# Moving the branch around the last sums of a mixture-of-experts layer

### What is the reference?

```
e_top, e_idx = lax.top_k(e_prob, TOP_K_EXPERTS)             # two experts for each token
for g in range(N_EXPERT_GROUPS):
    h1 = jnp.einsum('td,edf->tef', x2, w1[g])
    h3 = jnp.einsum('td,edf->tef', x2, w3[g])
    hh = jax.nn.silu(h1) * h3 * combine[:, g, :, None]
    y = y + jnp.einsum('tef,efd->td', hh, w2[g])
h = h + y                                                   # x + attention part + experts
```

### What does the change do?

On TensorE and VectorE, the order of two branches is exchanged: the one for `fullest > CAP` now stands ahead of the one for `fullest < CAP + 1`. On TensorE the adds of the last two experts, and their down projection, leave the branch and are run in both cases; only the identity products stay in it. The overflow branch gets one more round of adds and a semaphore, `left_used`, that SyncE awaits in its own overflow branch. VectorE's loop of first results and sums is written another way.

```diff
 # SyncE, in its overflow branch
             with sp.If(fullest > CAP):
                 sp.wait_ge(y_ev, EXPERTS)
+                sp.wait_ge(left_used, 1)
 # VectorE
-            with dve.If(fullest < CAP + 1):
-                step = Chain(dve, chain_y)
-                for i in range(2):
-                    first_result(i, step)
-                for i in range(NT):
-                    if i in (1, 2):
-                        first_result(i + 1, step)
-                    dve.wait_ge(sum_done, i + 1)
-                    for dh in range(2):
-                        half = h2[:, i, 512 * dh:512 * (dh + 1)]
-                        tt(half, half, ps[SUM_BANKS[i][dh]][:, :], ALU.add).then_inc(yf_ok, 1)
             with dve.If(fullest > CAP):
                 dve.wait_ge(left_lo, LEFT)
...
+            with dve.If(fullest < CAP + 1):
+                step = Chain(dve, chain_y)
+                first_result(0, step)
+                for i in range(NT):
+                    if i < NT - 1:
+                        first_result(i + 1, step)
+                    dve.wait_ge(sum_done, i + 1)
+                    for dh in range(2):
+                        half = h2[:, i, 512 * dh:512 * (dh + 1)]
+                        tt(half, half, ps[SUM_BANKS[i][dh]][:, :], ALU.add).then_inc(yf_ok, 1)
 # TensorE
-            with pe.If(fullest < CAP + 1):
-                pe.wait_ge(put_ok, 1)
-                pe.wait_ge(left_lo, 1)
+            pe.wait_ge(put_ok, 1)
+            pe.wait_ge(left_lo, 1)
...
+            for i in range(NT):
+                for dh in range(2):
+                    if (i, dh) != (3, 1):
+                        add_left(1, 1, i, dh)
+            with pe.If(fullest > CAP):
                 for i in range(NT):
                     for dh in range(2):
-                        if (i, dh) != (3, 1):
-                            add_left(1, 1, i, dh)
-                for i in range(NT):
-                    pe.wait_ge(ld_y[i][1], 16)
-                    for dh in range(2):
-                        last = mm(ps[SUM_BANKS[i][dh]][:, :], ident, yfin[:, i, 1, 512 * dh:512 * (dh + 1)],
-                                  start=False, stop=True)
-                    last.then_inc(sum_done, 1)
-
-            with pe.If(fullest > CAP):
-                down_left(1)
+                        ins = add_left(1, 1, i, dh, last=True)
+                ins.then_inc(left_used, 1)
                 with pe.Fori(1, BLOCKS) as blk:
...
+            with pe.If(fullest < CAP + 1):
+                for i in range(NT):
+                    pe.wait_ge(ld_y[i][1], 16)
+                    for dh in range(2):
+                        last = mm(ps[SUM_BANKS[i][dh]][:, :], ident, yfin[:, i, 1, 512 * dh:512 * (dh + 1)],
+                                  start=False, stop=True)
+                    last.then_inc(sum_done, 1)
```

More of the change, by code:

```diff
@@ L392, in program @@
     chain_y = sem("chain_y")
+    left_used = sem("left_used")
     st_zero, put_ok = sem("st_zero"), sem("put_ok")
@@ L1704, in down_left, with add_left @@
                 last.then_inc(dn_done, 1)
-            def add_left(s, n, i, dh, first=False):
+            def add_left(s, n, i, dh, first=False, last=False):
                 rows = slice(CAP * dh, CAP * (dh + 1))
                 return mm(ps[SUM_BANKS[i][dh]][:, :], put[s][rows, P * i:P * (i + 1)], yl[s][n][rows, :],
-                          start=first, stop=False)
+                          start=first, stop=last)
             down_left(0)
             up_products(1, 1, EXPERTS - 1, 16 * LOADS[1])
-            with pe.If(fullest < CAP + 1):
-                pe.wait_ge(put_ok, 1)
-                pe.wait_ge(left_lo, 1)
-                free = [(i, dh) for i in range(NT) for dh in range(2) if SUM_BANKS[i][dh] not in (3, 5, 7)]
-                for n in range(2):
-                    for i, dh in free:
-                        add_left(0, n, i, dh, first=n == 0)
-                down_left(1)
[L1722 to L1731, removed]
@@ new lines, in _ @@
+            pe.wait_ge(put_ok, 1)
+            pe.wait_ge(left_lo, 1)
+            free = [(i, dh) for i in range(NT) for dh in range(2) if SUM_BANKS[i][dh] not in (3, 5, 7)]
+            for n in range(2):
+                for i, dh in free:
+                    add_left(0, n, i, dh, first=n == 0)
+            down_left(1)
+            for i, dh in ((2, 1), (3, 0)):
+                for n in range(2):
+                    add_left(0, n, i, dh, first=n == 0)
+            pe.wait_ge(left_hi, LEFT)
@@ L1732, in _ @@
+            for i, dh in free + [(2, 1), (3, 0)]:
+                add_left(1, 0, i, dh)
+            pe.wait_ge(left_lo, LEFT)
+            for s in range(LEFT):
+                for n in range(2):
+                    add_left(s, n, 3, 1, first=s == 0 and n == 0)
+            for i in range(NT):
[3 more added lines that the diff above has]
+            with pe.If(fullest > CAP):
                 for i in range(NT):
```

### Where does the old version spend its time?

How to read it: one execution, slowest core, us unless ns; L and a number is a source line. 1 busy time by engine, 2 the same in 40 slices (tenths; PEclk the granted TensorE clock), 3 DMA queues, 4 the chain that set the end, 5 groups by cost and what they waited for, 6 DMA issues and landing times.

```text
span 669.4 us, 9481 instructions
## 1 busy us (share of the span) xinstructions
PE 601.6 (90%) x3448; PEld 409.1 (61%) x3448; DVE 264.2 (39%) x579; ACT 211.1 (32%) x387; POOL 91.3 (14%) x145
## 2 busy tenths in 40 slices
PE   2699999999999999999999975999999978878885
PEld 1685888876767676778888653555545534444442
DVE  3623334266665666677733562111111111110116
ACT  4531432404444444364422540222222211111110
POOL 3100000000000000000000012233333322222200
PEclk9999999999999999999999985999999988999999
DMA  7792640012423255112389495999999999999956
GB/s 249 201 250 81 190 203 0 1 37 40 83 61 95 63 95 188 63 58 68 125 314 405 141 367 220 363 407 406 405 409 407 407 407 407 408 408 407 403 227 264
DMA packets 61662, 156.19 MB, mean 233 GB/s; under 512 B 10805, under 2 KB 23605, under 8 KB 61633
## 3 DMA queue, kind: packets, MB, share of 16 engines
q1 hardware_dynamic: 56096, 145.49, 59.8%
q0 software_dynamic: 4960, 8.23, 3.3%
q10 hardware_dynamic: 576, 2.10, 0.8%
HBM read 147.56 MB, written 16.27 MB: 245 GB/s over the span
## 4 chain that ended last, share of the span: by engine, by line
PE 65%; DMA 20%; DVE 5%; issue 4%; ACT 3%; SPq 2%; POOL 1%; POOLq 0%; DVEq 0%; ACTq 0%
PE ps L1362 39%; DMA w<-in_w 10%; DMA xg<-hn_rows,ixg 8%; PE ps L1648 5%; PE ps L1678 4%; PE ps L1535 3%; PE ps L1463 2%; PE ps L1479 2%; PE ps L1631 2%; DMA xin<-in_x 1%; SPq L498 1%; PE ps L1418 1%; ACT probs L782 1%; PE ps L1709 1%; PE ps L1446 1%
## 5 line engine op out<-in xcount | busy, mean ns | idle before, releaser
L1648 PE MATMUL ps<-w,xT 128*64 128x256 f32 x1024 | 125.6, 396 | 20.9 <-DMA w<-in_w 19.5
L1648 PEld LDWEIGHTS ps<-w,xT 128*64 128x64 f32 x1024 | 76.4, 141 | 75.6 <-issue 35.5
L1294 DVE SCALAR_TENSOR_TENSOR hh<-ps,gcol,ex 128x128 f32<-128x128 f32 x32 | 11.2, 351 | 145.3 <-ACT ex L912 145.3
L1678 PE MATMUL ps<-w2s,hhT 128*64 128x512 f32 x240 | 59.3, 615 | 0.0
L908 ACT ACTIVATE xT<-ps 128x512 f32<-128x512 f32 x32 | 19.1, 597 | 119.3 <-PE ps L1631 119.3
L608 POOL DMA_INDIRECT xg<-hn_rows,ixg x32 | 33.6, 1051 | 25.4 <-POOL ixg L605 25.4
L1631 PE MATMUL ps<-cst,xg 128*128 128x128 f32 x128 | 24.8, 323 | 11.1 <-DMA xg<-hn_rows,ixg 11.1
L621 POOL DMA_INDIRECT y_rows<-ye,ixs x30 | 30.8, 1026 | 25.2 <-POOL ixs L618 23.1
L1297 DVE COPY hhT<-ps 128x128 f32<-128x128 f32 x32 | 9.3, 291 | 60.6 <-PE ps L1668 59.4
L923 ACT ACTIVATE ye<-ps 128x512 f32<-128x512 f32 x30 | 17.9, 597 | 40.4 <-PE ps L1678 40.4
L782 ACT ACTIVATE probs<-sc,nmx 128x144 f32<-128x144 f32 (+3 forms) x32 | 18.1, 568 | 36.1 <-DVE nmx L1077 36.1
(11 more groups left out here) (293 smaller groups left out, 1169.8 us busy)
## 6 DMA issues: line engine op xcount, KB each, us to landing
w<-in_w SPq DMA_DIRECT2D x128, 512.0 KB, 15.7
w2s<-in_w SPq DMA_DIRECT2D x32, 1024.0 KB, 18.1
land_b<-in_w_in SPq DMA_DIRECT2D x4, 2048.0 KB, 18.8
land_s<-in_w_in SPq DMA_DIRECT2D x8, 1024.0 KB, 10.4
y_rows<-zero_rows SPq DMA_DIRECT2D x8, 512.0 KB, 7.0
land_e<-in_w_out SPq DMA_DIRECT2D x2, 2048.0 KB, 9.0
yfin<-y_rows SPq DMA_DIRECT2D x8, 512.0 KB, 6.8
nfb<-nf_rows SPq DMA_DIRECT2D x4, 528.0 KB, 4.5
```

The source lines that it names most:

```text
L1648: last = mm(ps[2 + b][CAP * fh:CAP * (fh + 1), 0:2 * P].rearrange("p (w f) -> p w f", w=2), held, w13[s][:, :, h, k:k + P], start=c == 0 a ...
L1678: last = mm(ps[6 + b][CAP * dh:CAP * (dh + 1), :], hhT[b][:, CAP * j:CAP * (j + 1)], w2s[s][:, j, 512 * dh:512 * (dh + 1)], start=j == 0, ...
```

### What were the times without the change?

| what | value |
|---|---|
| median of three runs | 671.3 us |
| the profiled execution | 671.3 us, span 669.4 us |
| instructions | 9481 |
| mean granted clock | 0.971 |
| PE busy | 601.6 us (90%) |
| DVE busy | 264.2 us (39%) |
| DMA, mean over the span | 233 GB/s |

### What did the forecast say?

The stretch was taken as bound first by TensorE, then by VectorE, with no arithmetic removed. Of 0 to 2.1 us of exposed code fetch it took 1.5 us: 671.3 + 1.5 = 672.8 us, range 668.5 to 677.5.

### Faster or slower?

Slower: a run takes 0.76% more time than it did.

The changed kernel takes 677.28 us (median of 13 runs, 674.71 to 681.78), against 672.51 us for the kernel before (median of 13 runs on the same chips). The ratio is 1.0076, 95% interval [1.0052, 1.0100] (it isn't the quotient of the two medians, which is 1.0071): slower by 0.0076 x 672.5 = 5.1 us. The profiled execution took 677.01 us, its span is 675.1 us, and the mean granted clock is 0.968.

The account below looks back on a forecast made before the run.

Parts of the forecast that it names:

- nothing else changes on this route: TensorE and VectorE: same arithmetic in the same order; only the place of the skipped block is new.
- VectorE's skip: VectorE between 653.41 and 653.74: skips the overflow block in the middle, about 0 to 2.1 us exposed.
- 1.11 us to spare: VectorE, after adding two first results by 656.22: its wait for the first finished sum, which can hide a fetch.
- the size of the exposed fetch: TensorE between last add and first identity product, and VectorE: 0 to 2.1 us exposed, not added up; 1.5 us taken.
- the bound of the fetch: Code behind the skip, if it must be fetched: 3.2 us, the shortest landing in this stretch.
- 1.5 us of queued adds: TensorE from 653.80 to 655.31: adds already queued, behind which the fetch can hide.
- its rival case: Fetch queues behind eight result loads, two trips of 6.8 us: 12.1 us exposed, about 683 us; slower by over 1%: 0.11.
- a skip at the end costs nothing: End of VectorE's old code: stores land later than any skip under 4 us, so no gain; faster by over 1%: 0.04.

### Why was the prediction wrong, step by step?

**The main cause.** Moving the long overflow code in between made TensorE skip it in the middle of the last sums. By all that the runs show, the code behind the skip has to be fetched: TensorE idles 4.46 us, its granted clock falls to 0.50 (1.2 GHz) meanwhile, and the first of four sums takes 3.79 us instead of 1.93. Some 1.5 us come back at the end. The result is 677.28 us against 672.51, slower by 5.1 us, ratio 1.0076 [1.0052, 1.0100]; with TensorE's order of before put back and VectorE's new order kept, the ratio was 1.0017 [0.9990, 1.0045], and with only eight products skipped in the middle it was 1.0017 [0.9993, 1.0042].

The prediction said 672.8 us, 1.5 us above a kernel before of 671.3, within 668.5 to 677.5. The measured time lies just inside that range, at its upper end, and the change is over three times the forecast one; that the range still holds it is owed to its width and to the 1.47 us at the end, which the prediction had ruled out.

**Right: nothing else changes on this route.** The prediction said that the arithmetic and its order stay the same on both engines and that only the place of the skipped code is new. The traces show that, and the two kernels just named show that it is the place of the long code on TensorE that costs the time, as far as their intervals go (up to 0.45%).

**Partly right: VectorE's skip.** The prediction gave VectorE 1.11 us to spare and the same bound of 3.2 us as TensorE, so that up to 2.1 us might be exposed there. Its skip adds only 0.59 us of idle (0.92 against 0.33): with TensorE's order restored, VectorE still waits 0.56 us for TensorE, so nothing of it is exposed.

**Wrong: the size of the exposed fetch.** The prediction took 3.2 us, the shortest landing of a transfer in this stretch, as the bound of the fetch, set 1.5 us of queued adds against it, and took 1.5 us as the result. The idle behind the last add is 4.46 us, with those adds already hidden. The bound itself, which was the landing of a store, was a little short: even with the DMA engines nearly idle (four loads of results left out) 2.03 us stay exposed, against 3.2 - 1.5 = 1.7 us. The larger miss is the queueing. In the changed kernel the DMA engines are busy for 0.78 of that stretch with the loads of results, and with them the idle is 2.43 us longer. The prediction had this queueing only in its rival case, and priced it there with two trips of 6.8 us, so 12.1 us exposed, too much by far.

**Wrong by omission: the clock.** No term stood for what an idle TensorE does to its clock. The granted clock was 1.00 up to the skip, 0.77 on average over the idle stretch, and 0.50 over the first sum; that is 1.86 us. With five more products, which add zeros, ahead of the skip the idle was 0.33 us, the clock stayed at 1.00 and the first sum took 1.99 us.

**Wrong: a skip at the end costs nothing.** The prediction looked for a gain only from VectorE's old skip at the end, and ruled it out because the stores land later than such a skip takes. It is TensorE's skip that counts, and it doesn't have to last longer than the stores. In the three kernels in which TensorE skips the long code at the end (the one before among them; two of the three have VectorE's new order) the last two stores land after 3.7 to 3.9 us, and 4.7 to 5.1 us pass from VectorE's last add to the end; in the four where it doesn't, the stores land after 2.8 us, and 3.2 to 3.5 us pass. With the long code left out of TensorE's program altogether the kernel was faster than before, ratio 0.9957 [0.9935, 0.9978]. The likely reason is that the fetch behind the skip shares the DMA engines with the stores: two records of 16 KB of kind "instruction" are gone with the skip. That is the 1.47 us by which the changed kernel loses less than 4.46 + 1.86 us.

So the forecast had the right place and named the right cost, the fetch, but gave 1.5 us where 5.1 us were measured: the exposed idle was mis-sized by 3 us, the clock was left out (1.9 us), and the 1.5 us at the end were not seen either.

### What carries over to other kernels?

Keep rarely taken code out of the straight path of the engine that ends last: what the engine skips must either be short or stand where nothing waits, and even at the very end the skip cost 1.5 to 1.9 us here, under the last stores. Where a long skip can't be avoided, put it behind work that is already queued and not under large transfers; here the same skip exposed 4.46 us under the loads, 2.03 us with the DMA engines free, and 0.33 us behind 4.4 us of queued products. And price an idle of some microseconds on TensorE with what comes after it: here 4.46 us of idle brought 1.86 us more at half clock.

### What did the runs show of the hardware?

- An idle put down to "issue" that stands in front of a line, with no transfer or engine behind it, can be a fetch of code: 4.46 us behind a long skip, none behind a short one. The records of kind "instruction" show when fetches run, but not for which engine. The trace of the changed kernel has 15 of them on one queue, 0.25 MB in all, so about 16 KB each, and 13 on another, 0.11 MB, so about 8 KB each. The Trainium skill, "Runtime: NRT & Kernel Launch", section "Instruction fetch mechanics", gives refills in blocks of 16 KiB; the first queue agrees, and the second shows smaller ones.
- On TensorE a test and a short skip cost nothing that the trace shows. "Advanced Engine Details and Errata", section "Control Flow Timing", in the Trainium skill has a compare-and-branch at about 108 ns; this case agrees in so far as the eight skipped products left no idle on TensorE at all.
- TensorE's sequencer runs ahead of its products far enough that ten records of 0.44 us hid all of the wait but 0.33 us.
- After an idle of 2.03 us the next products ran mostly at half clock (0.55 on average, first sum 3.55 us); after one of 0.33 us the clock was still 1.00 (1.99 us).
- A long skip that nobody waits for still costs time where it falls under the last stores: 3.9 against 2.8 us to landing.
